# A hybrid convolution and state-space block on eight cores: weight buffers on freed activation tiles, a gated linear unit in two parts, and powers of a step matrix made by GpSimd

### What is the reference?

```python
h = rms_norm(x, norm_pre_g)                       # x: (1, 512, 2048)
proj = h @ w_in                                   # 2048 -> 6144
b_gate, c_gate, v, z_conv = split(proj[..., :4096], 4)
u, z_ssm = split(proj[..., 4096:], 2)             # 1024 each
y_conv = b_gate * causal_dwconv(c_gate * v, conv_w, conv_b) * silu(z_conv)
# s5 branch: 64 groups of 16 channels, 64 complex states each
bu = einsum(u, B_bar);  s_t = lam * s_(t-1) + bu_t   # scan over all 512 positions
y = gelu(Re(C s) + d_skip * u)
y = y * sigmoid(y @ w_glu + b_glu)                # "glu"
y_ssm = y * silu(z_ssm)
x = x + rms_norm(concat([y_conv, y_ssm]) @ w_out, norm_post_g)
```

### What was edited?

Units. The u units, the g units and the jobs get new places; the first u unit comes one place earlier, the first part of quarter 3 eleven places later. The extra 11 buffers now lie on the first 11 tiles of hx, with a pair of views (w_raw, w_lo) each, and each is free when the part of quarter 3 that reads its tile is done: tiles 0 to 3 after part 0, 4 to 7 after part 1, 8 to 10 after part 2. x_res, g_post and the other late tiles move behind them, and the load of x_res waits for the last u unit.

```diff
-U_AT = (2, 5, 8, 11, 17, 22, 33, 38, 47, 49, 57, 68, 74, 77, 85, 90)
+U_AT = (1, 4, 8, 13, 18, 25, 34, 37, 48, 50, 59, 71, 85, 86, 89, 91)
+G_AT = (105, 106, 107, 108, 109, 110, 114, 115)
...
-_free = [0] * RING + [LAST[f"u{QUARTERS - 1}"] + 1] * MORE
+_free = [0] * RING + [U_AT[(QUARTERS - 1) * UQ + k // UQ] + 1 for k in range(MORE)]
...
-X_AT = {0: 0, 1: 2, 2: 3, 3: 5, 4: 6, 5: 8, 6: 9, 7: 11}
+X_AT = {0: 0, 1: 2, 2: 3, 3: 5, 4: 7, 5: 7, 6: 10, 7: 10}
...
-            if i == N_TOP + 16:
+            if i == RES_AT:
+                sp.wait_ge(units_done, LAST[f"u{QUARTERS - 1}"] + 1)
                 sp.dma_start(x_res[:, :, :], own).then_inc(res_in, 16)
```

```diff
             elif what == "gelu":
-                for r in range(QUARTERS):
+                js = slice(0, JT - JQ) if which == 0 else slice(JT - JQ, JT)
+                for r in range(QUARTERS - 1) if which == 0 else (QUARTERS - 1,):
                     await_taken(act, "y", r)
-                act.activation(y[:, :, :], y[:, :, :], ACT.Gelu_apprx_tanh).then_inc(gelu_done, 1)
+                act.activation(y[:, js, :], y[:, js, :], ACT.Gelu_apprx_tanh).then_inc(gelu_done, 1)
...
+        def share_u():
+
+            r = QUARTERS - 1
+            dve.wait_ge(units_done, LAST[f"u{r}"] + 1)
+            await_made(dve, "v", (r - 1, 1))
+            await_made(dve, "uT", r - 1)
+            src = psum[:, U_BANK + 1, :].rearrange("p (t n) -> p t n", n=UN)
+            ts(u_prior[:, 2, :], src[:, 0, :], stats[:, 4, 2:3], mult).then_inc(u_shared, 1)
+            ts(u_prior[0:OWN, 3, :], src[0:OWN, 1, :], stats[0:OWN, 4, 3:4], mult).then_inc(u_shared, 1)
+            ts(u_own[OWN:, :], src[OWN:, 1, :], stats[OWN:, 4, 3:4], mult).then_inc(u_shared, 1)
...
                 if name == "g":
-                    if k == 0:
-                        pe.wait_ge(gelu_done, 1)
+                    if k in (0, JT - JQ):
+                        pe.wait_ge(gelu_done, 1 if k == 0 else 2)
```

```diff
+            pw = powers[r]
+            pool.tensor_copy(pw[:, :, :, 0], lam1[:, :, qs]).then_inc(tables_ready, 1)
+            pool.wait_ge(tables_ready, r + 1)
+            for i in range(NTILE - 1):
+                known, by = pw[:, :, :, i], jp[:, 1, :, :]
+                for c in range(2):
+                    ins = tt(power_x[:, c, :, :], known, by[:, c, :].unsqueeze(1).to_broadcast([P, 2, QT]), mult)
+                link(ins)
+                tt(pw[:, 0, :, i + 1], power_x[:, 0, 0, :], power_x[:, 1, 1, :], sub)
+                ins = tt(pw[:, 1, :, i + 1], power_x[:, 0, 1, :], power_x[:, 1, 0, :], add)
+                if i < NTILE - 2:
+                    link(ins)
+            ins.then_inc(powers_ready, 1)
...
             elif piece == 2:
-                dve.wait_ge(tables_ready, r + 1)
-                src = sums[:, :, :, NTILE - 1]
-                for i in range(NTILE - 2, -1, -1):
-                    times_jump(prev, src, jump[r][:, 1, :, :])
-                    link(tt(prev[:, :, :], prev[:, :, :], sums[:, :, :, i], add))
-                    src = prev
-                times_jump(prev, prev, lam1[:, :, qs])
+                dve.wait_ge(powers_ready, r + 1)
+                for d in range(2):
+                    ins = tt(prev_x[:, d, :, :, :], sums[:, :, :, :],
+                             powers[r][:, d, :, :].unsqueeze(1).to_broadcast([P, 2, QT, NTILE]), mult)
+                link(ins)
+                tt(prev_i[:, 0, :, :], prev_x[:, 0, 0, :, :], prev_x[:, 1, 1, :, :], sub)
+                link(tt(prev_i[:, 1, :, :], prev_x[:, 0, 1, :, :], prev_x[:, 1, 0, :, :], add))
+                link(dve.tensor_reduce(prev[:, :, :], prev_i[:, :, :, :], AXES.X, add))
```

The jobs that the prediction speaks of, in the new table:

```diff
-    (10, "bT", 0, 0), (10, "bT", 1, 1), (14, "bT", 2, 0), (14, "bT", 3, 1), (19, "sums", 0, 0), (24, "rows", 0, 1),
+    (10, "bT", 0, 0), (10, "bT", 1, 1), (13, "bT", 2, 0), (13, "bT", 3, 1), (20, "sums", 0, 0), (23, "rows", 0, 1),
...
+    (80, "lam", (2, 0), 2), (82, "lam", (2, 1), 2), (84, "lam", (2, 2), 2), (86, "lam", (2, 3), 3),
+    (90, "turn", "b", 2), (99, "y", 1, 0), (111, "v", (2, 0), 3), (111, "v", (2, 1), 1), (111, "uT", 2, 2),
+    (111, "lam", (3, 0), 0), (111, "lam", (3, 1), 3), (111, "lam", (3, 2), 1), (112, "lam", (3, 3), 2),
```

More of the change, by code:

```diff
@@ L51 @@
 COL = {"b": 0, "c": DC, "v": 2 * DC, "zc": 3 * DC, "u": 4 * DC, "zs": 4 * DC + DS}
-U_AT = (2, 5, 8, 11, 17, 22, 33, 38, 47, 49, 57, 68, 74, 77, 85, 90)
[L53 to L57, removed]
+U_AT = (1, 4, 8, 13, 18, 25, 34, 37, 48, 50, 59, 71, 85, 86, 89, 91)
+G_AT = (105, 106, 107, 108, 109, 110, 114, 115)
+STREAM = [(c, k, 0) for c in CHUNKS for k in range(KT)]
+N_TOP = len(U_AT) + len(STREAM)
+STREAM += [("out", k, half) for k in range(JT) for half in range(2)]
+STREAM += [("out", JT + k, half) for half in range(2) for k in range(JT)]
+UNITS = len(U_AT) + len(G_AT) + len(STREAM)
 RING, MORE, HI = 9, 11, 2
+RES_AT = N_TOP + 14
 def unit_of(i):
@@ L66, in unit_of @@
         return "u", n // UQ, n % UQ
[L67 to L76, removed]
+    if i in G_AT:
+        return "g", G_AT.index(i), 0
+    return STREAM[i - sum(at < i for at in U_AT) - sum(at < i for at in G_AT)]
 LAST = {}
@@ L131 @@
 DVE_ORDER = (
[L132 to L135, removed]
+    ("own", 0), ("rest", 0), ("sum", 0), ("lo", 0), ("own", 1), ("rest", 1), ("sum", 1), ("own", 2), ("rest", 2),
@@ L136 @@
+    ("sum", 2), ("lo", 1), ("own", 3), ("rest", 3), ("sum", 3), ("own", 4), ("rest", 4), ("sum", 4), ("rest", 5),
+    ("own", 5), ("sum", 5), ("lo", 2), ("own", 6), ("rest", 6), ("rest", 7), ("sum", 6), ("own", 7), ("sum", 7),
+    ("lo", 3), ("norms", 0), ("zero", 0), ("lo", 4), ("q", 0), ("rows", 0), ("q", 1), ("q", 2), ("q", 3), ("lo", 5),
     ("lo", 6), ("piece", (0, 0)), ("piece", (0, 1)), ("lo", 7), ("piece", (0, 2)), ("piece", (0, 3)),
-    ("piece", (0, 4)), ("piece", (0, 5)), ("lo", 8), ("lo", 9), ("piece", (0, 6)), ("halo", 1), ("piece", (0, 7)),
@@ L159 @@
+    ("uT", 2), ("lam", (3, 0)), ("lam", (3, 1)), ("lam", (3, 2)), ("lam", (3, 3)), ("turn", "zc"), ("hi", 12),
+    ("hi", 13), ("hi", 14), ("decay", 3), ("hi", 15), ("u", 3), ("v", (3, 0)), ("v", (3, 1)), ("uT", 3),
+    ("chunk", 4), ("turn", "zs"), ("gelu", 0), ("gelu", 1), ("chunk", 5), ("turn", "g"), ("half", 0),
 )
@@ L217, in build @@
     hx, _ = place("hx", [P, KT, 2, SEQ], F32R, r_h)
-    x_res, n = place("x_res", [P, 2, N], F32, r_h)
+    for s in range(MORE):
+        w_raw.append(place(f"w_raw{RING + s}", [P, UW], F32, r_h + s * UW * 4)[0])
+        w_lo.append(place(f"w_lo{RING + s}", [P, UW], F32R, r_h + s * UW * 4)[0])
+    x_res, n = place("x_res", [P, 2, N], F32, r_h + MORE * UW * 4)
     g_post, n = place("g_post", [P, 2, N], F32, n)
@@ L247, in build @@
     turn[2] = buf("turn2", [P, 2, QT, OWN + 1])
-    jump = [buf(f"jump{s}", [P, 2, 2, QT]) for s in range(QUARTERS)]
+    jump = buf("jump", [P, 2, 2, QT])
     zeros = buf("zeros", [P, 8], F32R)
     jump_x = buf("jump_x", [P, 2, QT])
+    powers = [buf(f"powers{s}", [P, 2, QT, NTILE]) for s in range(QUARTERS)]
+    power_x = buf("power_x", [P, 2, 2, QT])
     r_u = region(NTILE * UN * 4)
@@ L944, in _ @@
                 input_matrix(which)
+            elif what == "u":
+                share_u()
             elif what == "piece":
@@ L1014, in unit @@
             elif name == "out":
-                if i == N_TOP:
-                    pe.wait_ge(u_taken, QUARTERS * (NTILE + 1))
+                if k == 0 and part == 0:
+                    await_u(QUARTERS - 1)
                 if part == 0 and k % JT == 0:
```

80 lines of the change are left out of this document (40 added, 40 removed), and 14 rows, old and new, of the table _JOBS.

### Where does the old version spend its time?

One profiled execution on the slowest core, in us unless ns is written; L12 is line 12 of the kernel. 1 busy time (PEld: TensorE's weight loads), 2 busy tenths in 40 slices (PEclk: granted clock), 3 DMA queues, 4 the chain that ended last, 5 costly groups with the idle time before them and its releaser, 6 DMA issues.

```text
span 319.5 us, 5355 instructions; the slowest of 8 cores (313.9 to 319.5 us)
## 1 busy us (share of the span) xinstructions
PE 276.1 (86%) x2080; PEld 166.1 (52%) x2080; DVE 170.2 (53%) x348; ACT 90.6 (28%) x157; POOL 136.3 (43%) x273
## 2 busy tenths in 40 slices
PE   0539999999999999999999869999999994786670
PEld 0129777647654475659847266787766521222110
DVE  1188574798002997039898078496820798001003
ACT  3276782421123111621300016532013300220002
POOL 0788877999948999925996000000000000000000
PEclk9956999999999999999999979999999996599995
DMA  7999984583848858597379997825998999999952
GB/s 197 294 334 317 327 283 138 178 246 91 267 148 232 268 198 213 154 255 246 124 182 296 329 355 232 254 70 190 282 324 273 286 330 315 338 338 332 322 219 66
DMA packets 21960, 78.64 MB, mean 246 GB/s; under 512 B 2608, under 2 KB 2736, under 8 KB 21936
## 3 DMA queue, kind: packets, MB, share of 16 engines
q1 hardware_dynamic: 21360, 77.08, 77.2%
q10 hardware_dynamic: 576, 1.23, 1.3%
HBM read 77.78 MB, written 0.52 MB: 245 GB/s over the span
## 4 chain that ended last, share of the span: by engine, by line
PE 70%; DMA 23%; DVE 2%; ACT 2%; SPq 1%; issue 0%; DVEq 0%; ACTq 0%
DMA w_raw<-weights 19%; PE psum L988 13%; PE psum L1009 11%; PE psum L1010 10%; PE psum L1011 10%; PE psum L1036 9%; PE psum L1040 5%; DMA xs<-window 4%; PE psum L1108 3%; PE psum L1096 2%; PE psum L1115 2%; PE psum L1007 1%; DVE w_lo L782 1%; PE psum L1079 1%; PE psum L1124 1%; PE psum L1084 1%
## 5 line engine op out<-in xcount | busy, mean ns | idle before, releaser
L1009 PE MATMUL psum<-w_hi,hx 128*128 128x256 f32 x256 | 77.7, 304 | 3.4 <-DVE w_lo L782 3.4
L1010 PE MATMUL psum<-w_lo,hx 128*128 128x256 f32 x256 | 74.4, 290 | 0.0
L1011 PE MATMUL psum<-w_hi,hx 128*128 128x256 f32 x256 | 74.1, 290 | 0.0
L1009 PEld LDWEIGHTS psum<-w_hi,hx 128*128 128x128 f32 x256 | 50.9, 199 | 15.0 <-issue 10.6
L782 DVE TENSOR_TENSOR w_lo<-w_raw,w_hi 128x1024 fp32r<-128x1024 f32 x16 | 21.7, 1355 | 56.5 <-ACT w_hi L537 56.4
L1010 PEld LDWEIGHTS psum<-w_lo,hx 128*128 128x128 f32 x256 | 51.0, 199 | 0.0
L1011 PEld LDWEIGHTS psum<-w_hi,hx 128*128 128x128 f32 x256 | 51.0, 199 | 0.0
L1036 PE MATMUL psum<-w_raw,h_own 128*32 128x512 f32 x256 | 42.2, 621 | 8.7 <-DMA par<-small 8.7
L988 PE MATMUL psum<-w_raw,h_own 128*64 128x512 f32 x192 | 44.5, 600 | 0.5 <-DMA w_raw<-weights 0.5
L1040 PE MATMUL psum<-w_raw,h_halo 128*32 128x512 f32 x128 | 32.2, 607 | 0.0
L537 ACT ACTIVATE w_hi<-w_raw 128x1024 fp32r<-128x1024 f32 x16 | 16.9, 1057 | 38.2 <-DMA w_raw<-weights 38.2
(11 more groups left out here) (182 smaller groups left out, 417.8 us busy)
## 6 DMA issues: line engine op xcount, KB each, us to landing
w_raw<-weights SPq DMA_DIRECT2D x136, 512.0 KB, 8.3
xs<-window SPq DMA_DIRECT2D x8, 512.0 KB, 19.6
b_nat<-b_in ACTq DMA_DIRECT2D x1, 512.0 KB, 10.7
c_nat<-c_in ACTq DMA_DIRECT2D x1, 512.0 KB, 14.5
x_res<-own SPq DMA_DIRECT2D x1, 512.0 KB, 21.5
g_post<-norm_post_g SPq DMA_DIRECT2D x2, 256.0 KB, 18.5
result<-x_res SPq DMA_DIRECT2D x4, 128.0 KB, 2.4
par<-small ACTq DMA_DIRECT2D x1, 173.0 KB, 7.5
```

The costliest lines, as they stand in the source:

```text
L1009: pe.matmul(dst, hx[:, k, 0, ts_], hi[:, cs], start=False, stop=False)
L1010: pe.matmul(dst, hx[:, k, 0, ts_], lo[:, cs], start=False, stop=False)
L1011: ins = pe.matmul(dst, hx[:, k, 1, ts_], hi[:, cs], start=False, stop=last and t % 2 == 1)
```

### How fast was the old version?

| what | value |
|---|---|
| median of 3 runs | 323.44 us (321.12 to 323.93) |
| profiled execution | 321.34 us |
| its span, on the slowest core, core 2 | 319.5 us (all cores 313.9 to 319.5) |
| PE busy | 276.1 us, 86% |
| DVE, POOL, ACT busy | 170.2, 136.3, 90.6 us |
| bytes moved | 78.64 MB, mean 246 GB/s |

### What did the forecast say?

PE was taken to bound the kernel first, then the transfers from the end of u. The 319.5 us span less 18.9, with other terms 0 or already inside it, gave 300.6, scaled to 304 us; range 296 to 314.

### Faster or slower?

New time over old: 0.942, so faster.

The changed kernel takes 303.55 us (median of 4 runs, 302.81 to 304.07), against 322.48 us for the kernel before: a ratio of 0.942, with a 95% interval of 0.936 to 0.948. A second set of runs gave 302.92 us and 0.940 (0.937 to 0.944). The prediction said 304, in a range of 296 to 314.

The account below looks back on a forecast made before the run.

Parts of the forecast that it names:

- Stream: Loads behind u3.0: earlier buffers let 44 pieces run from 217.6, the last landing at 291, span -18.9 us.
- Start: First u units: shorter wait for w_lo, then b_pad limits; u0.2 ends at 46.0 against 50.92, -5.0 us.
- Middle: PE's stall for w_lo of u2.3: change put at 0, bounds -5.9 and +3 us.
- Shorter piece 2: VectorE's piece 2 on the way to mix_low: 2.5 us shorter, hidden by 2 us behind the last loads, counted 0.
- the share of u: Last u evacuated by two engines at once: mix_low a little earlier than 275, in a step counted as 0.
- Powers by POOL: POOL's 13 added operations per quarter: 2.4 to 8.1 us, covered by 16 us or more before quarter 3's lam jobs, cost 0.
- Rival (d): POOL's powers hold up PE at quarter 3's lam jobs; 20 us per quarter eats the 19 gained; chance 0.04.
- rival (e): Each added POOL operation waits for one of VectorE's: 16.1 us per quarter, PE waits 8 us, end 312; chance 0.04.
- HBM figure: Loads behind u3.0 at about 358 GB/s: 44 pieces in 64.4 us, ending some 7 us earlier; not used in the sum.

Follow-up runs that it names:

- e3: Changed kernel, but the first w_hi and w_lo stand where they stood before, behind b_pad and the window's second group: 310.59 us, 0.964 of before.
- e4: Changed kernel, but ScalarE makes the third w_hi and second b_pad earlier and VectorE makes the third w_lo ahead of a sum: 301.66 us, 0.936 of before.
- e2: Kernel before, with only the eleven extra buffers moved onto the first hx tiles and opened with the parts of quarter 3: 316.56 us, 0.984 of before.
- e7: Changed kernel, but four loads behind u3.0 (units 105, 110, 112, 113) are left out: 299.2 us.
- e1: Changed kernel, but the eleven extra buffers open all at once after the last u unit, as before the change: 314.2 us, 0.978 of before.
- e6: Changed kernel, but the gelu is one activation and all eight g units stand behind the last y job: 306.7 us, 0.953 of before.
- e11: Changed kernel, but VectorE waits for POOL's powers without using them and does piece 2 as the old chain of jumps and additions: 306.71 us, 0.953 of before.
- e8: Changed kernel, but ScalarE alone takes the last quarter of u out of PSUM, without VectorE's share: 303.56 us, 0.943 of before.
- e5: Changed kernel, but POOL makes no powers and VectorE does piece 2 as the old chain of jumps and additions: 312.7 us.
- e10: Changed kernel, but POOL makes the first power thirteen times per quarter, adding 48 small operations to the 13: 321.1 us, 1.001 of before.

### Why was the prediction right, and where its steps were not?

**Stream.** u3.0 was said to end at 217.6 and ended at 217.9; the 44 pieces were said to take 73 us and took 292.09 - 217.9 = 74.2, 1.69 each; the 9.6 us behind were exact. The sum holds beyond core 4: in the two runs of the changed kernel, in e3 and in e4 the last load lands 71.9 to 76.9 us behind u3.0 on every core, while u3.0 itself ends anywhere from 209 to 224 us. With 55 pieces (e2) it is 88.7 to 92.0 us, with 40 (e7) 67.4 to 70.1. What the step did not say is that the transfers would be nearly full well ahead of u3.0: 0.94 from 176 us on, against 0.78 before. e1 has this too, so it comes with the rest of the change; the early buffers are what keeps the stream from falling to 0.59 in quarter 3. These runs move PE's whole order, so that u3.0 alone, with the same loads ahead of it, would move the end is not shown.

**Start: mis-sized.** The sum had -5.0 at u0.2 (46.0). Slowest core against slowest core it was -1.2 (49.7 against 50.9); the median of the cores was 47.0 against 50.2, -3.2. The named limit, b_pad, was the right one (done at 40.1, predicted 39.1). What the step lacked is the clock: on core 4 u0.0 came early, PE then waited 4.1 us, and behind that idle time the clock was at the 1.2 GHz level (0.50 from 40 to 44 us), as the 6 in slice 5 shows. The second pair of bT jobs took 1.94 us and u0.2 7.5 (42.2 to 49.7); on core 0, which waited 1.4 us and kept 1.00, it was 1.07 and 5.8. So part of an early start was given back by the wait that it made longer; e4 gets it.

**Middle: mis-sized the other way.** The sum had 0. From u0.2 to u2.2 core 4 needs 122.7 us where core 2 needed 121.9, with two plain units and a turn more, 2.2 us: -1.4. From u2.2 to u2.3 it is 192.6 - 172.4 = 20.2 against 21.3, with about 1.0 us more of work: the stall and its low clock cost 2.0 less. Up to u3.0 nothing more came. So -1.2, -1.4 and -2.0 make -4.6, where one step had said -5.0 and the next 0. The end of u3.0 was right to 0.3 us because two errors cancelled, and that was luck.

**Shorter piece 2: failed.** The step read "That is hidden by 2 us: 0", and looked at the tail alone. There it holds: mix_low came at 271 instead of the 275 predicted, with a cover of 6.5 us on core 4 (4 to 7 from e6) against 2. From u3.3 to mix_low it is 32.0 us on core 4 and was 46.7 on core 2 before; 7 to 9 of that go back when the glu is one part again (e6, 7 predicted), some 3 with the long piece 2 (e11, 2.5 predicted), nothing with the share of u (e8); the rest was not taken apart. But the same edit acts in all quarters, and at the y jobs of quarters 0 and 1, which the new order puts close to their states, the long piece costs some 3 us (e11). Since the order of jobs and the shorter piece came together, the time was not seen in the sum.

**Powers by POOL: right in its number, wrong in its cover.** 3.0 to 4.9 us per quarter against 2.4 to 8.1, tables of quarter 3 done at 179 against a need at 198: cost 0. What the step did not see is that POOL's later phase keeps its tables off VectorE: without powers the kernel is some 9 us slower (e5), 6 of them beyond what the longer piece costs by itself (e11). Rival (d) exists and has about the price that it was given (18.6 us per quarter cost some 18, P = 20 was said to cost 19), but decides at quarter 2 (e10).

The rule of the Trainium skill, "SBUF — State Buffer", section "SBUF: two separate sides", by which VectorE's operations with two SBUF inputs and GpSimd's hold each other up, was put beside rival (e), as a cost of the change. Here the rows speak for it with the sign turned round, as a cost of leaving the powers out: beside POOL's larger operations, VectorE's with two SBUF inputs go from 0.8 to 1.8 and 2.3 us (e5), the one that reads PSUM stays at 0.685, and POOL's go from 0.69 to 1.6 and 1.7. Of rival (e), that each added small operation waits for one of VectorE's, little is seen: one in 13 takes 1.1 us in quarters 1 and 2 of core 4 (1.12 us at 110.66), none in quarter 3.

**HBM figure.** The Trainium skill, "DMA: Bandwidth & Descriptors", section "Specifications", gives about 358 GB/s for the HBM side of one core. An estimate from this figure is 217.9 + 64.4 = 282.3 for the last load, 9.8 us before it landed; the prediction's "some 7 us" is the distance to its lower bound of 289.3, to its 291 it is 9. The stream ran at 309 to 320 GB/s, and the row decided.

### What carries over to other kernels?

Where loads follow compute through a small ring, count the pieces that are left when the space opens, and move either the opening or the count: here the release alone brought 1.6%, the rest of the change 2.2%, both together 5.8%. When an order puts jobs closer to what feeds them, an edit that is hidden at the tail can pay in every stage, so each stage needs its own sum. And when VectorE and POOL work on SBUF at once, what an edit moves in time on one of them changes how long the other takes.

### What did the runs show of the hardware that was not expected?

A VectorE multiplication of 128x512 from SBUF took 0.80 us on the mean in the changed kernel, with POOL on tiles of 128x64 to 128x256, and 1.55 (e11) and 1.78 us (e5) with POOL on larger ones; from PSUM it took 0.685 us in each. And PE that arrives earlier at a wait can leave it later: u0.2 of core 4, with the earliest u0.0 of all cores, was the last to end. In the second run of the kernel the core with the earliest u0.0 waited 1.9 us there, was granted 0.63 from 40 to 44 us and ended u0.2 in the middle of the field; five cores that waited 1.3 to 1.8 us kept 1.00. So being last is not the rule, but the lower clock behind the longer waits came back.
